# Expert weights of a gMLP and mixture-of-experts layer loaded in transfers of 4 MB instead of 2 MB

## The chip, the cores and the metric

The kernel runs on one core of one Trainium2 chip. The metric is the device time of one execution in microseconds (us), as the median of the runs of a kernel. TensorE (PE in the profile) multiplies matrices from SBUF into PSUM; VectorE (DVE) and ScalarE (ACT) move and transform what lies between; SyncE (SP) issues every transfer here, and 16 DMA engines carry them.

## The reference, cut to what matters

One decoder layer on 256 tokens of 2048 features, all float32: a chunked gMLP mixer with a residual, then a mixture of 16 experts of which each token takes two, then a final RMSNorm.

```python
def mixer_gmlp(h, w_in, v_gain, w_s, b_s, w_out):
    z = jax.nn.gelu(h @ w_in)
    u, v = jnp.split(z, 2, axis=-1)
    v = rmsnorm(v, v_gain)
    ...
    return (u * sv.reshape(bsz, s, A_WIDTH)) @ w_out

def expert_block(args):
    xblk, e = args
    hid = jax.nn.silu(xblk @ w_gate[e]) * (xblk @ w_up[e])
    return hid @ w_down[e]

h = x
y = rmsnorm(h, norm_mix_g[0])
h = h + mixer_gmlp(y, ...)
y = rmsnorm(h, norm_ffn_g[0])
h = h + grouped_moe(y, router_w, router_b, moe_w_gate[0], moe_w_up[0], moe_w_down[0])
return rmsnorm(h, final_g)
```

Of an expert, w_gate and w_up are 2048 x 1024 and w_down is 1024 x 2048: 8 MB each in float32, 24 MB for an expert and about 403 million bytes for all sixteen.

## The kernel before, in words

The first part is the mixer. Its weights come in 1 MB transfers, are split by VectorE into a high and a low half (lines 595 and 597) and multiplied in three products each (lines 931 to 933). It ends about 292 us into the execution. Then the router picks the experts.

The second part works on **items**: one expert with up to 64 of its tokens. Here there are 16 items, one for each expert (192 transfers of expert weights over 12 for each item); the first 14 are written out on the queue that loads, the 15th is the one turn of a loop, the 16th is written out again. An item has 12 **steps**, each on one 2 MB block of weights, which the code calls a double: steps 1 to 8 are gate and up in turns (`gate_or_up`, line 1100, 8 products of 128x512), steps 9 to 12 are down (line 1156, 8 products). Between the steps TensorE does what belongs to the neighbouring items: it gathers the next item's token rows with a selection matrix (`gather`, line 1060), transposes them (line 1068), transposes the hidden activations after step 8 (line 1141) and scatters the last item's output back (line 1079), which VectorE adds to `acc` (line 818). Each step ends with an increment of the semaphore `step_done`.

A 2 MB block is 16 KB in each of 128 partitions: partition p holds 4 neighbouring rows of gate or up (rows 4p to 4p+3 of a group of 512), or 2 of down. There are ten slots of that size in a ring and, for the first item alone, an eleventh in `acc`. SyncE issues the loads in the order of the steps (line 342). The first eleven wait for the parts of the mixer that lie in the slot's memory; of the others, load number q (from 0) waits for `step_done` to reach q-10 up to q = 20 and q-9 from then on, that is, for the step that emptied its slot. The queue is in order: a load that waits holds up those behind it.

After step 8 of an item come the two silu halves (lines 528 and 529), the products of VectorE (lines 844 and 846), the transposes (line 1141) and the copy at line 531; only then can step 9 begin. After the last step come the scatter, the last norm and four stores of 512 KB.

## Time and profile before

| what | value |
|---|---|
| median of 3 runs | 1229.05 us (1227.3 to 4555.09) |
| the profiled execution, its own time | 1229.05 us |
| its span, first to last instruction | 1227.3 us |
| mean granted TensorE clock | 0.995 |
| PE busy, share of the span | 1145.6 us, 93% |
| DVE busy | 386.6 us, 32% |
| ACT busy | 118.7 us, 10% |
| bytes moved by the DMA engines, mean rate | 460.71 MB, 375 GB/s |
| chain that ended last | PE 57%, DMA 40% |

A busy share is a mean over the mixer and the items, which have different limits. The page also cuts the span into 40 equal slices of 30.7 us; the slices of the DMA rate show where the mixer ends. The 1.75 us between the span and the execution's own time lie outside the first and last instruction.

### The profile page before, as it was taken

How to read it: one execution, taken by the hardware profiler on the slowest of the kernel's cores; microseconds unless marked ns; L12 is line 12 of the kernel's file. 1: busy time of each engine (PE TensorE's matmuls, PEld its weight loads, DVE VectorE, ACT ScalarE, POOL GpSimd, SP SyncE). 2: the span in 40 equal slices, each digit the busy share in tenths (PEclk: the TensorE clock that was granted, in tenths of full speed). 3: DMA queues.
4: the chain of work that ended last, by engine and by line, in shares of the span. 5: the costliest groups of instructions: out<-in, count | busy, mean ns of one | idle time of the engine just before them, and what ended most of it. 6: DMA issues, size and time to landing. Idle time of an engine off the chain costs nothing.

```text
span 1227.3 us, 12163 instructions
## 1 busy us (share of the span) xinstructions
PE 1145.6 (93%) x5201; PEld 521.3 (42%) x5201; DVE 386.6 (32%) x581; ACT 118.7 (10%) x202; POOL 8.2 (1%) x24
## 2 busy tenths in 40 slices
PE   7999999999999999999998898898989898989876
PEld 6788888887333333333323232322222323222222
DVE  6867787776222111121111111111111111111113
ACT  1312002011020000000000000101000000000002
POOL 0200000000000000000000000000000000000000
PEclk9999999999999999999999999999999999999998
DMA  9866554597999999999999999999999999999994
GB/s 348 297 201 204 195 172 148 191 425 314 370 427 427 427 427 428 426 427 427 427 427 426 427 428 427 427 427 427 426 427 426 427 429 427 426 428 427 427 426 198
DMA packets 45280, 460.71 MB, mean 375 GB/s; under 512 B 5272, under 2 KB 6832, under 8 KB 20400
## 3 DMA queue, kind: packets, MB, share of 16 engines
q1 hardware_dynamic: 45232, 459.98, 90.7%
q8 instruction: 41, 0.67, 0.2%
q14 instruction: 7, 0.06, 0.0%
HBM read 457.86 MB, written 2.10 MB: 375 GB/s over the span
## 4 chain that ended last, share of the span: by engine, by line
PE 57%; DMA 40%; DVE 2%; ACT 1%; issue 0%; SPq 0%; DVEq 0%
DMA blocks<-in_moe_w_up 28%; PE bank L1100 17%; PE bank L1156 11%; PE bank L931 7%; DMA late_b<-in_moe_w_up 7%; PE bank L933 7%; PE bank L932 7%; DMA blocks<-in_moe_w_down 4%; PE bank L1060 3%; PE bank L1079 2%; PE bank L1068 2%; DVE y L827 1%; PE bank L976 1%; PE bank L905 0%; DMA blocks<-in_a_w_in 0%
## 5 line engine op out<-in xcount | busy, mean ns | idle before, releaser
L818 DVE TENSOR_TENSOR acc<-acc,bank 128x512 f32<-128x512 f32 x128 | 82.1, 684 | 443.9 <-PE bank L1079 443.9
L1100 PE MATMUL bank<-blocks,xg_a 128*64 128x512 f32 x832 | 189.5, 597 | 14.8 <-DMA blocks<-in_moe_w_gate 12.6
L1100 PE MATMUL bank<-blocks,xg_b 128*64 128x512 f32 x800 | 180.4, 596 | 16.4 <-DMA blocks<-in_moe_w_up 13.9
L1156 PE MATMUL bank<-blocks,sil 128*64 128x512 f32 x816 | 182.5, 596 | 11.4 <-DMA blocks<-in_moe_w_down 10.8
L597 DVE TENSOR_TENSOR w_lo<-blocks,w_hi 128x1024 fp32r<-128x1024 f32 x96 | 117.7, 1226 | 3.3
L1100 PEld LDWEIGHTS bank<-blocks,xg_a 128*64 128x64 f32 x832 | 56.8, 136 | 142.4 <-issue 114.2
L1100 PEld LDWEIGHTS bank<-blocks,xg_b 128*64 128x64 f32 x800 | 54.9, 137 | 137.7 <-issue 101.0
L1156 PEld LDWEIGHTS bank<-blocks,sil 128*64 128x64 f32 x816 | 56.1, 137 | 127.4 <-issue 100.2
L844 DVE TENSOR_TENSOR sil<-sil,bank 64x512 f32<-64x512 f32 x16 | 11.1, 691 | 280.0 <-ACT sil L528 280.0
L595 DVE CAST w_hi<-blocks 128x1024 fp32r<-128x1024 f32 x96 | 67.7, 706 | 62.3 <-PE bank L933 61.4
L931 PE MATMUL bank<-w_hi,act_first 128*128 128x512 f32 x192 | 77.1, 402 | 0.8 <-DVE act_first L612 0.8
L931 PE MATMUL bank<-w_hi,act_second 128*128 128x512 f32 x192 | 75.7, 394 | 0.7 <-DVE w_lo L597 0.7
L933 PE MATMUL bank<-w_hi,act_first 128*128 128x512 f32 x192 | 75.6, 394 | 0.0
L932 PE MATMUL bank<-w_lo,act_first 128*128 128x512 f32 x192 | 75.6, 394 | 0.0
L933 PE MATMUL bank<-w_hi,act_second 128*128 128x512 f32 x192 | 74.8, 390 | 0.0
L932 PE MATMUL bank<-w_lo,act_second 128*128 128x512 f32 x192 | 74.8, 389 | 0.0
L1079 PE MATMUL bank<-y,back 64*128 64x512 f32 x256 | 73.3, 641 | 0.0
L1060 PE MATMUL bank<-x,pick 128*64 128x512 f32 x256 | 61.2, 598 | 0.0
L522 ACT COPY back<-bank 128x256 f32<-128x256 f32 x16 | 6.0, 372 | 437.2 <-PE bank L1129 437.2
L1079 PEld LDWEIGHTS bank<-y,back 64*128 64x128 f32 x256 | 20.1, 184 | 52.1 <-issue 49.5
L931 PEld LDWEIGHTS bank<-w_hi,act_first 128*128 128x128 f32 x192 | 36.6, 191 | 9.0 <-issue 1.2
L933 PEld LDWEIGHTS bank<-w_hi,act_first 128*128 128x128 f32 x192 | 36.6, 191 | 7.9
(180 smaller groups left out, 725.5 us busy)
## 6 DMA issues: line engine op xcount, KB each, us to landing
blocks<-in_moe_w_gate SPq DMA_DIRECT2D x53, 2048.0 KB, 41.9
blocks<-in_moe_w_down SPq DMA_DIRECT2D x51, 2048.0 KB, 45.3
blocks<-in_moe_w_up SPq DMA_DIRECT2D x49, 2048.0 KB, 44.2
blocks<-in_a_w_in SPq DMA_DIRECT2D x31, 1024.0 KB, 5.5
late_b<-in_moe_w_up SPq DMA_DIRECT2D x14, 2048.0 KB, 43.7
late_a<-in_moe_w_gate SPq DMA_DIRECT2D x11, 2048.0 KB, 43.0
blocks<-in_a_w_out SPq DMA_DIRECT2D x16, 1024.0 KB, 5.2
late_a<-in_moe_w_down SPq DMA_DIRECT2D x7, 2048.0 KB, 45.3
```

The source lines that it names most:

```text
L595: V.tensor_copy(w_hi[:, k % 2, :], raw).then_inc(hi_split, 1)
L597: V.tensor_tensor(w_lo[:, k % 2, :], raw, w_hi[:, k % 2, :].bitcast(f32), ALU.subtract)\
L818: V.tensor_tensor(acc[:, b, cols], acc[:, b, cols], bank[5 + j % 3][:, :], ALU.add)\
L827: V.tensor_copy(x_row, bank[7][:, :]).then_inc(row_b_ready, 1)
L931: T.matmul(dst, hi, wh, start=(k == 0), stop=False)
L932: T.matmul(dst, hi, wl, start=False, stop=False)
L933: last = T.matmul(dst, lo, wh, start=False, stop=(k == KD - 1))
L1060: last = T.matmul(bank[6 + jj][h * TOK:(h + 1) * TOK, :], pick[:, b, :], x[:, b, c * BANK:(c + 1) * BANK], start=(b == 0), stop=(b == NB - 1))
L1068: last = T.transpose(bank[6 + jj][:, s * P:(s + 1) * P], every(4, x_row, s), ident[:, :])
L1079: T.matmul(bank[5 + j % 3][:, :], back[h * TOK:(h + 1) * TOK, b * P:(b + 1) * P], y[h * TOK:(h + 1) * TOK, jj, :], start=True, stop=True). ...
L1100: ins = T.matmul(bank[c][at:at + TOK, :], xg(unit // 2 * 4 + s), slot(r)[:, s * F + c * BANK:s * F + (c + 1) * BANK], start=(unit < 2 and ...
L1156: ins = T.matmul(bank[2 + c // 2][at:at + TOK, :], hidden, slot(r)[:, s * D + c * BANK:s * D + (c + 1) * BANK], start=(j == 0 and s == 0), ...
```

## The change

Of the ten slots of 16 KB per partition, five pairs of 32 KB are made (`QUADS`), and for this the two late buffers become one (`late`). Partition p now holds 8 neighbouring rows of gate or up and 4 of down, so that the 32 KB of a partition are one run in memory. An item has six such blocks, called quads: gate, up, gate, up, down, down, and its 12 steps use half a quad each: gate, gate, up, up, gate, gate, up, up, then down four times. The first eleven loads stay 2 MB, with the waits they had; then come the first two halves of item 2, the twelfth half of item 1 (in this order), and from there quads, each after the step that empties the second half of its pair. The last two steps of the last item are loaded as halves again. The token rows are gathered and scaled in the order of the new rows (`columns_of`, `row_gain`, whose own load of 8 KB is added to the mixer's part), and the transposes of the hidden activations take every fourth column instead of every second. The numbers of products, copies and steps stay.

```diff
+    PAIRS = 5
+    ITEM_QUADS = 6
...
-        late_a = sb("late_a", [P, 2 * HALF])
+        late = sb("late", [P, 2, 2 * HALF])
         acc = sb("acc", [P, NB, D])
-        late_b = sb("late_b", [P, 2 * HALF])
...
-        gate_v = w_gate[0].rearrange("e (j p s) c -> p e j (s c)", p=P, s=4)
-        up_v = w_up[0].rearrange("e (j p s) c -> p e j (s c)", p=P, s=4)
-        down_v = w_down[0].rearrange("e (j p s) c -> p e j (s c)", p=P, s=2)
+        gate_v = w_gate[0].rearrange("e (j p s) c -> p e j (s c)", p=P, s=8)
+        up_v = w_up[0].rearrange("e (j p s) c -> p e j (s c)", p=P, s=8)
+        down_v = w_down[0].rearrange("e (j p s) c -> p e j (s c)", p=P, s=4)
...
-        HOMES = [blocks[:, 4, :], blocks[:, 5, :], blocks[:, 7, :], blocks[:, 0, :], blocks[:, 1, :], late_a[:, :],
-                 blocks[:, 2, :], blocks[:, 3, :], late_b[:, :], blocks[:, 6, :], early_acc]
...
-        LOOP_SLOT = [slot_at(PLAIN * ITEM_DOUBLES + w) for w in (0, 1, 2, 3, 4, 5, 0, 1, 6, 7, 8, 9)]
-        LOOP_FREE = [6 - 12, 7 - 12, 4 - 12, 5 - 12, 6 - 12, 7 - 12, 0, 1, 8 - 12, 9 - 12, 10 - 12, 11 - 12]
-        LAST_SLOT = [LOOP_SLOT[w] for w in (2, 3, 4, 5, 6, 7, 8, 9, 10, 11, 2, 3)]
-        LAST_FREE = [2 - 12, 3 - 12, 4 - 12, 5 - 12, 6 - 12, 7 - 12, 8 - 12, 9 - 12, 10 - 12, 11 - 12, 0, 1]
-        BEFORE_LOOP = [len([q for q in range(PLAIN * ITEM_DOUBLES) if slot_at(q) == r]) for r in range(SLOTS)]
+        QUADS = [blocks[:, 4:6, :], blocks[:, 0:2, :], blocks[:, 2:4, :], late[:, :, :], blocks[:, 6:8, :]]
+        SINGLES = [(0, 0), (0, 1), (4, 1), (1, 0), (1, 1), (3, 0), (2, 0), (2, 1), (3, 1), (4, 0)]
+        FIRST_HOME = [QUADS[r][:, h, :] for r, h in SINGLES] + [early_acc, QUADS[4][:, 1, :]]
+        FIRST_LOAD = [(single_loaded[q], 16) for q in range(SLOTS + 1)] + [(single_loaded[2], 32)]
+        SECOND_LOAD = [(single_loaded[0], 32), (single_loaded[1], 32)]
+
+        def quad_at(n):
+
+            return n % PAIRS
+
+        LOOP_START = (PLAIN - 1) * ITEM_QUADS
+        LOOP_QUAD = [quad_at(LOOP_START + w) for w in (0, 1, 2, 0, 3, 4)]
+        LOOP_FREE = [7 - 12, 5 - 12, 7 - 12, 1, 9 - 12, 11 - 12]
+        LAST_QUAD = [LOOP_QUAD[w] for w in (1, 2, 3, 4, 5, 1)]
+        LAST_FREE = [3 - 12, 5 - 12, 7 - 12, 9 - 12, 11 - 12, 1]
+        BEFORE_LOOP = [len([n for n in range(1, LOOP_START) if quad_at(n) == r]) for r in range(PAIRS)]
...
+            def source(expert, w):
+                return (gate_v, up_v)[w % 2][:, expert, w // 2, :] if w < 4 else down_v[:, expert, w - 4, :]
+
+            def load_half(expert, unit, dst, loaded):
+                h = unit % 2
+                src = source(expert, unit // 2)
+                if isinstance(expert, int):
+                    sp.dma_start(dst, src[:, h * 2 * HALF:(h + 1) * 2 * HALF]).then_inc(loaded, 16)
                 else:
-                    src = down_v[:, expert, unit - GU, :]
-                dst = slot(r)
+                    sp.dma_start(dst.unsqueeze(1), src[:, :, h * 2 * HALF:(h + 1) * 2 * HALF]).then_inc(loaded, 16)
+
+            def load_quad(expert, w, r, loaded):
+                dst = QUADS[r].rearrange("p h n -> p (h n)")
                 if not isinstance(expert, int):
                     dst = dst.unsqueeze(1)
-                sp.dma_start(dst, src).then_inc(loaded, 16)
-
-            for q in range(PLAIN * ITEM_DOUBLES):
-                if q > SLOTS:
-
-                    sp.wait_ge(step_done, q - SLOTS + (1 if q > 2 * SLOTS else 0))
-                elif q == 1:
+                sp.dma_start(dst, source(expert, w)).then_inc(loaded, 16)
+
+            for q in range(SLOTS + 1):
+                if q == 1:
...
+                load_half(0, q, FIRST_HOME[q], FIRST_LOAD[q][0])
+
+            for unit in range(2):
+
+                sp.wait_ge(step_done, unit + 1)
+                load_half(1, unit, slot_of(1, unit), SECOND_LOAD[unit][0])
+
+            sp.wait_ge(step_done, 3)
+            load_half(0, SLOTS + 1, FIRST_HOME[SLOTS + 1], FIRST_LOAD[SLOTS + 1][0])
+            for n in range(1, LOOP_START):
+
+                sp.wait_ge(step_done, (5, 8, 9, 12)[n - 1] if n < PAIRS else 2 * (n - PAIRS + 1) + ITEM_DOUBLES)
+                load_quad(n // ITEM_QUADS + 1, n % ITEM_QUADS, quad_at(n), quad_loaded[quad_at(n)])
...
-                for unit in range(ITEM_DOUBLES):
-                    sp.wait_ge(step_done, i * ITEM_DOUBLES + (LOOP_FREE[unit] + 1))
-                    load_double(expert, unit, slot_of(i, unit), load_of(i, unit)[0])
+                for w in range(ITEM_QUADS):
+                    sp.wait_ge(step_done, i * ITEM_DOUBLES + (LOOP_FREE[w] + 1))
+                    load_quad(expert, w, quad_of(i, w), quad_load(i, w)[0])
 
             expert = expert_of(last_item)
-            for unit in range(ITEM_DOUBLES):
-                sp.wait_ge(step_done, last_item * ITEM_DOUBLES + (LAST_FREE[unit] + 1))
-                load_double(expert, unit, slot_of(last_item, unit, last=True), double_loaded[LAST_SLOT[unit]])
+            for w in range(ITEM_QUADS - 1):
+                sp.wait_ge(step_done, last_item * ITEM_DOUBLES + (LAST_FREE[w] + 1))
+                load_quad(expert, w, LAST_QUAD[w], quad_loaded[LAST_QUAD[w]])
+            sp.wait_ge(step_done, last_item * ITEM_DOUBLES + (LAST_FREE[ITEM_QUADS - 1] + 1))
+            for unit in range(ITEM_DOUBLES - 2, ITEM_DOUBLES):
+                load_half(expert, unit, slot_of(last_item, unit, last=True), load_of(last_item, unit, last=True)[0])
 
...
-                gain = ffn_gain[:, 8 * g:8 * g + 8].rearrange("p (h s) -> p s h", h=2)
+                gain = row_gain[:, 8 * g:8 * g + 8].rearrange("p (h s) -> p s h", h=2)
...
+            def columns_of(cols, h):
+                return cols.rearrange("p (n h s) -> p n h s", h=2, s=4)[:, :, h, :]
             def gather(jj):
                 for b in range(NB):
                     for h in range(2):
-                        c = 2 * jj + h
                         last = T.matmul(bank[6 + jj][h * TOK:(h + 1) * TOK, :], pick[:, b, :],
-                                        x[:, b, c * BANK:(c + 1) * BANK], start=(b == 0), stop=(b == NB - 1))
+                                        columns_of(x[:, b, jj * PIECE:(jj + 1) * PIECE], h),
+                                        start=(b == 0), stop=(b == NB - 1))
                 last.then_inc(gathered, 1)
...
-                    r = slot_of(i, unit, last)
+                    weights = slot_of(i, unit, last)
                     pe.wait_ge(*load_of(i, unit, last))
                     for s in range(4):
                         for c in range(2):
-                            at = TOK * ((unit + c) % 2)
-                            ins = T.matmul(bank[c][at:at + TOK, :], xg(unit // 2 * 4 + s),
-                                            slot(r)[:, s * F + c * BANK:s * F + (c + 1) * BANK],
-                                            start=(unit < 2 and s == 0), stop=(unit >= GU - 2 and s == 3))
+                            at = TOK * ((unit // 2 + c) % 2)
+                            ins = T.matmul(bank[c][at:at + TOK, :], xg(unit // 4 * 8 + unit % 2 * 4 + s),
+                                            weights[:, s * F + c * BANK:s * F + (c + 1) * BANK],
+                                            start=(unit in (0, 2) and s == 0), stop=(unit in (GU - 3, GU - 1) and s == 3))
                     ins.then_inc(step_done, 1)
...
-                                      every(2, hid[:, f // 2 * SEQ:(f // 2 + 1) * SEQ], f % 2), ident[:, :])
+                                      every(4, hid[:, :], f), ident[:, :])
```

The queue of SyncE around the first steps, before (names: `late_a`, `late_b` and `acc` are slots outside `blocks`; a 128x4096 transfer is 2 MB). This is the end of the first eleven loads and the six behind them:

```order
L342 DMA late_b<-in_moe_w_down 128x4096 [waits tile_used]
L342 DMA blocks<-in_moe_w_down 128x4096 [waits quarters_done]
L342 DMA acc<-in_moe_w_down 128x4096 [waits sq_v_done]
L342 DMA blocks<-in_moe_w_down 128x4096 [waits step_done]
L342 DMA blocks<-in_moe_w_gate 128x4096 [waits step_done]
L342 DMA blocks<-in_moe_w_up 128x4096 [waits step_done]
L342 DMA blocks<-in_moe_w_gate 128x4096 [waits step_done]
L342 DMA blocks<-in_moe_w_up 128x4096 [waits step_done]
L342 DMA late_a<-in_moe_w_gate 128x4096 [waits step_done]
```

The same place in the changed kernel (a 128x8192 transfer is 4 MB):

```order
L360 DMA late<-in_moe_w_down 128x4096 [waits tile_used]
L360 DMA blocks<-in_moe_w_down 128x4096 [waits quarters_done]
L360 DMA acc<-in_moe_w_down 128x4096 [waits sq_v_done]
L360 DMA blocks<-in_moe_w_gate 128x4096 [waits step_done] x2
L360 DMA blocks<-in_moe_w_down 128x4096 [waits step_done]
L368 DMA blocks<-in_moe_w_up 128x8192 [waits step_done]
L368 DMA blocks<-in_moe_w_gate 128x8192 [waits step_done]
L368 DMA late<-in_moe_w_up 128x8192 [waits step_done]
L368 DMA blocks<-in_moe_w_down 128x8192 [waits step_done] x2
```

The twelfth half of the first item moved behind two halves of the second item, and from there one 4 MB transfer stands where two of 2 MB stood.

The end of the same queue, the loads of the last item and what follows them, in the changed kernel:

```order
L368 DMA blocks<-in_moe_w_gate 128x8192
L368 DMA blocks<-in_moe_w_up 128x8192 [waits step_done]
L368 ISA [waits step_done]
L368 DMA late<-in_moe_w_gate 128x8192
L368 DMA blocks<-in_moe_w_up 128x8192 [waits step_done]
L368 DMA blocks<-in_moe_w_down 128x8192 [waits step_done]
L362 DMA blocks<-in_moe_w_down 128x4096 [waits step_done]
L362 ISA
L362 DMA blocks<-in_moe_w_down 128x4096
L424 DMA blocks<-in_final_g 128x2048 [waits step_done]
L430 DMA out<-acc 128x1024 [waits out_ready] x4
```

Five quads stand where ten loads of 2 MB stood; the last two steps keep a transfer of 2 MB each, and the final gain's load and the four stores come behind them as before.

## Rows read from the trace of the kernel before

**Rows 1.** the page, parts 1 and 2: busy time, and the rate in 40 slices.

```profile
PE 1145.6 (93%) x5201; PEld 521.3 (42%) x5201; DVE 386.6 (32%) x581; ACT 118.7 (10%) x202; POOL 8.2 (1%) x24
...
GB/s 348 297 201 204 195 172 148 191 425 314 370 427 427 427 427 428 426 427 427 427 427 426 427 428 427 427 427 427 426 427 426 427 429 427 426 428 427 427 426 198
```

**Rows 2.** stretches: PE, PEld, DVE, ACT, POOL busy us, PEclk, DMA share, GB/s.

```profile
10.00:28.00 18.00, 18.00 (x79) 14.65 (x80) 12.92 (x17) 1.86 (x3) 0.00 (x0) 1.00 1.03 409
284.00:292.00 8.00, 7.99 (x38) 6.37 (x37) 5.44 (x7) 0.00 (x0) 0.00 (x0) 1.00 0.40 137
312.00:318.00 6.00, 6.00 (x30) 2.19 (x28) 2.80 (x9) 0.00 (x0) 0.00 (x0) 1.00 0.94 366
318.00:324.00 6.00, 6.00 (x30) 2.01 (x28) 0.01 (x1) 0.00 (x0) 0.00 (x0) 1.00 0.96 370
360.00:600.00 240.00, 238.79 (x1090) 79.01 (x1088) 42.92 (x76) 16.17 (x30) 0.00 (x0) 1.00 1.01 427
660.00:1100.00 440.00, 396.50 (x1770) 127.56 (x1768) 70.92 (x130) 28.67 (x53) 0.00 (x0) 1.00 1.01 427
```

**Rows 3.** chain of waits, two neighbouring items: start us, us, what.

```profile
965.86 44.16 DMA blocks<-in_moe_w_up
...
1024.71 44.55 DMA blocks<-in_moe_w_up
```

**Rows 4.** DMA issues of the span: count, KB each, median us to landing.

```profile
blocks<-in_moe_w_gate SPq DMA_DIRECT2D x53, 2048.0 KB, 41.9
```

**Rows 5.** timeline of PE, item 2: start us, us, line, operation, tiles, count.

```profile
357.02 3.60 PE L1100 MATMUL bank<-blocks,xg_a 128*64 128x512 f32 x16
...
382.93 1.94 PE L1060 MATMUL bank<-x,pick 128*64 128x512 f32 x8
...
409.38 3.60 PE L1100 MATMUL bank<-blocks,xg_a 128*64 128x512 f32 x16
```

**Rows 6.** timeline of the DMA queue of SP around the first steps.

```profile
287.89 0.33 SPq L342 DMA_DIRECT2D blocks<-in_moe_w_up  x1
...
310.54 0.33 SPq L342 DMA_DIRECT2D blocks<-in_moe_w_down  x1
315.69 0.33 SPq L342 DMA_DIRECT2D blocks<-in_moe_w_gate  x1
319.95 0.33 SPq L342 DMA_DIRECT2D blocks<-in_moe_w_up  x1
...
326.81 0.33 SPq L342 DMA_DIRECT2D blocks<-in_moe_w_up  x1
...
339.36 0.33 SPq L342 DMA_DIRECT2D blocks<-in_moe_w_gate  x1
346.93 0.33 SPq L342 DMA_DIRECT2D late_b<-in_moe_w_up  x1
```

**Rows 7.** timeline of PE, last item, step 8 to the scatter.

```profile
1188.13 3.65 PE L1100 MATMUL bank<-blocks,xg_b 128*64 128x512 f32 x16 [1.24 <-DMA blocks<-in_moe_w_up]
1193.89 0.74 PE L1141 MATMUL bank<-ident,sil 128*128 128x128 f32 x4 [2.11 <-DVE sil L846]
1195.31 5.35 PE L1156 MATMUL bank<-late_a,sil 128*64 128x512 f32 x16 [0.68 <-ACT sil L531]
1200.49 7.04 PE L1156 MATMUL bank<-blocks,sil 128*64 128x512 f32 x32
1207.74 3.65 PE L1156 MATMUL bank<-blocks,sil 128*64 128x512 f32 x16 [0.21 <-DMA blocks<-in_moe_w_down]
1211.33 5.52 PE L1079 MATMUL bank<-y,back 64*128 64x512 f32 x16
```

**Rows 8.** a stretch of 5 us in that place, columns as in Rows 2.

```profile
1195.00:1200.00 5.00, 4.69 (x14) 1.46 (x16) 0.00 (x0) 0.26 (x1) 0.00 (x0) 0.66 1.00 426
```

**Rows 9.** weight loads by line: duration ns min/median/max, first and last start us.

```profile
L905 PEld LDWEIGHTS bank<-ident,x x32: 138/140/231, 4.8 to 31.1; 128*128 128x128 f32 x32
```

**Rows 10.** the same for the transposes of the hidden activations.

```profile
L1141 PEld LDWEIGHTS bank<-ident,sil x64: 194/209/216, 341.4 to 1194.2; 128*128 128x128 f32 x64
```

More of the change, by code:

```diff
@@ L1094, in gate_or_up @@
                 def gate_or_up(unit):
-                    r = slot_of(i, unit, last)
+                    weights = slot_of(i, unit, last)
                     pe.wait_ge(*load_of(i, unit, last))
@@ L1147, in item @@
                 for unit in range(GU, ITEM_DOUBLES):
[L1148 removed]
+                    weights, j = slot_of(i, unit, last), unit - GU
                     pe.wait_ge(*load_of(i, unit, last))
```

56 lines of the change are left out of this document (32 added, 24 removed).

## The prediction, made before the changed kernel had run

> **What bounds the kernel now.** I read the page's two lines of slices first. TensorE is busy 93% of the span [rows 1], which alone would make it the bound, but the rate of the DMA engines tells another story: from the twelfth slice of 30.7 us to the last but one it stands at 426 to 429 GB/s without a break [rows 1], and the long stretches 360 to 600 and 660 to 1100 us read 427 both, at a DMA share of 1.01 [rows 2]. TensorE had 238.79 of 240 us to do in the first of them and 396.50 of 440 in the second [rows 2]. So the items have two regimes with one and the same transfer rate. At first TensorE lives from eleven blocks loaded ahead: an item takes it 52.35 us (357.02 to 409.38 [rows 5]). When the reserve is eaten, an item takes what its 24 MB take: 58.85 us from one item to the next (965.86 to 1024.71 [rows 3]), 4.90 us for each 2 MB. The transfers are queued, issued about 42 us ahead of their landing [rows 4], and never stop. The time is therefore: the start of the unbroken stream, plus bytes over rate, plus what TensorE and the norm do behind the last landing. TensorE counts only at the two ends, as long as its item stays under 58.85 us. The change touches all three terms.
>
> **The rate.** The stream carries 192 blocks of 2 MB less the 11 loaded early. In the changed kernel five of the 181 are still 2 MB (two halves of item 2, one of item 1, two of the last item) and 176 go as 88 quads. Two stretches of before carry the same kind of load in runs of different length: runs of 4 KB at 409 GB/s (10 to 28 us) and runs of 16 KB at 427 [rows 2]. Over 16 engines 409 GB/s is 65,536 B in 160.2 ns, one run of 4 KB for each engine; 4.904 us for 2 MB, 8 runs of 16 KB for each engine, is 613.0 ns for one. The line through both is 0.03685 ns for a byte plus 9.3 ns for a run. On that line a run of 32 KB takes 1216.7 ns where two of 16 KB take 1226.0. A quad is 8 such runs for each engine, so it gains 74 ns, and 88 quads gain **6.5 us**; the rate would read about 430 GB/s. Bounds: no gain at all, if a run of 32 KB is cut in two on its way or the 9.3 ns is of another origin; and 13 us, the whole 9.3 ns on each of the 1408 runs of 16 KB that an engine carries here. I take the line's value, as the same unit changes by a factor of 4 between its two rows and by 2 here.
>
> The Trainium skill, DMA: Bandwidth & Descriptors, Bandwidth, puts the fixed overhead of a packet at about 3 cycles, which at its fabric clock of 850 MHz is 3.5 ns; an estimate from that page would gain 2.5 us in place of 6.5. The traces' two rates speak for the larger figure.
>
> **The start of the stream.** Before, the load behind step 1 is issued at 310.54 us, the next behind steps 2 and 3 at 315.69 and 319.95, then one behind every step [rows 6]. A load that is issued into an empty queue is worth a start 1.5 us later: the one of 287.89 [rows 6] has by 292 moved 137 GB/s x 8 us = 1.10 MB [rows 2], 2.56 us at full rate, so it stands as if begun at 289.4. By that measure the first three loads run 312.0 to 316.9, 317.2 to 322.1 and 322.1 to 327.0, in both kernels; the dents of 366 and 370 GB/s from 312 to 324 us [rows 2] are this hand-over. Before, the fourth and fifth wait ready. After the change the next issue is quad 1, which needs both halves of its pair and waits for step 5, at 326.81; it counts from 328.3, 1.3 us of idle DMA, and ends at 338.1. Quad 2 waits for step 8, at 339.36; it counts from 340.9, 2.8 us idle, and ends at 350.7. Quad 3 is issued behind step 9 at 346.93 [rows 6], in time, and from there a quad is issued every 2 steps of TensorE (8.7 us on the mean) against 9.8 us of transfer, so that the queue only grows. **+4.1 us**, between 2.8 (quad 1 just in time) and 5.5. None of these loads is late for TensorE: quad 1 feeds the steps from 366 us on. Later the five pairs hold as many bytes as the ten slots. A quad is issued at the latest when both halves are used, some 8 to 17 us after it landed, and the engines come to its successor 39 us after that landing. I cost this at nothing; the cover is the three quads between. At the seam to the loop the fourth quad waits for step 2 of its own item and holds up two others on SP; two quads are in flight then (about 12 us of work left), so this too is hidden.
>
> **The end.** Before, step 8 of the last item begins with its landing at 1188.13, and the hidden stage follows: transposes at 1193.89, step 9 at 1195.31, steps 10 and 11 from 1200.49, over at 1207.53, and step 12 at 1207.74 with the last landing [rows 7]. TensorE and the stream arrive together there, within 0.2 us. After the change steps 7 and 8 come in one quad, which lands where step 8's block landed, but has two steps of work: 7.04 us [rows 7] in place of 3.65. Steps 9 to 11 have no slack to make it up, so step 12 starts 3.4 us later less 0.2: **+3.2 us**. Bounds: +1.5, when the 5.35 us of step 9 shrink to 3.65 (the granted clock fell from its upper level of 2.4 GHz, a mean of 0.66 in those 5 us [rows 8], after TensorE had waited for silu), and +5 when more of it runs at the lower level. The rest of the end is the same work.
>
> **What else is moved.** The gather now reads its moving operand as runs of 4 floats with 4 left out, where it read 512 in a row. 16 of its instructions cost an item 2 x 1.9 us [rows 5]. The nearest row of a stride is a weight load: 138 to 140 ns contiguous [rows 9], 209 with every second float [rows 10], a factor of 1.5. With that factor on the gather an item takes TensorE 1.9 us more, 54.3, still under 58.85; at the start it would move the first steps by 1 to 3 us. I take 0, since every touched group of four is used whole, and keep +3. The transposes at line 1141 go from every second to every fourth column; every second is already at the slow 209 ns, and all but the last item's lie under the stream, so I cost this at nothing. The load of `row_gain`, 8 KB among the mixer's transfers, and the exchange of gate and up are hidden in the same way.
>
> The Trainium skill, SBUF — State Buffer, Door 1: The DMA port swizzle, has lines of 16 bytes of which two or more accesses run at full bandwidth. By it the gather costs nothing more, and the weight load with every second float should not either; that one took 209 ns, so the rule does not settle the matter here.
>
> **Sum**: 4.1 - 6.5 + 3.2 = +0.8 us on the profiled execution's 1229.05 us (span 1227.3 and 1.75 around it), which is also the median of the runs shown: **1229.8 us**, no change that can be measured; 2% (24.6 us) is about what a measurement of this kernel can tell from none.
>
> **Rivals.**
> - *The longer runs bring nothing* (the change doesn't do what it is said to do). Then the stream still reads 427 GB/s and the ends remain: 1229.05 + 7.3 = 1236.4 us. For it: the trace has no run over 16 KB, and a line through two points is met by both whatever the cause. Chance 0.13.
> - *The gather becomes the bound* (slower). If the moving operand with a stride is read at the rate of the strided weight load, 128 columns in 209 ns, 512 columns take 836 ns and the 16 instructions 13.4 us instead of 3.8: TensorE's item is 52.35 + 9.6 = 62.0 us and over the stream's. It decides from the point where the gather takes over 10.3 us an item, 2.7 times what it does. From 306.9 us: 15 x 62.0 + 48 for the last item without a gather + 17.6 behind it = 1302 us. Against it: whole groups of four are read. Chance 0.06.
> - *The stream slows with the longer pitch* (slower). Neighbouring partitions read at addresses 32 KB apart where they were 16 KB apart. If that costs as much as runs of 4 KB do, 409 GB/s, 88 quads (369 MB) take 902 in place of 864 us: 1229.05 + 38 + 7.3 = 1275 us. It decides within this measurement from 419 GB/s on. Against it: the 4 KB runs, also 16 KB apart, lie on a plain line with the others. Chance 0.05. The Trainium skill, DMA: Bandwidth & Descriptors, Latency and other measured facts, has rates that fall with row pitches of 512 KiB and more; no run here shows any such pitch.
> - *The stream gains over 2%*: 32 us less of 864, 444 GB/s. The line's own limit without any cost of a run is 434. Chance 0.02.
>
> **The numbers.** My forecast has 0.74. Its own range goes from 1229.05 - 13 + 2.8 + 1.5 = 1220 to 1229.05 + 0 + 5.5 + 5 + 3 = 1242, and that holds the first rival too. The two have 0.87, the three others are outside, and some of the 0.87 goes to misjudged ends: 1220 to 1242 for 8 in 10. Faster by over 2%: 0.02; slower: 0.06 + 0.05 = 0.11; within 2%: the rest, 0.87.
>
> **What would show it.** Rate: 430 GB/s from 400 to 1100 us and an item period of 58.4 us. Start: idle DMA near 327 and 339 us, about 4 us together. End: step 12 of the last item about 3 us behind its landing. The gather's instruction at 592 ns. Wrong if the rate stays at 427 or falls, if gaps appear in the stream behind 400 us, or if TensorE's item exceeds the stream's.

## The result

| | before | changed |
|---|---|---|
| median, 22 runs each | 1228.78 us | 1226.36 us |
| lowest and highest | 1227.21 to 4555.09 | 1223.15 to 1229.64 |
| ratio, 95% interval | | 0.9983, 0.9977 to 0.9988 |
| the profiled execution, its own time and span | 1229.05, 1227.3 us | 1226.38, 1224.6 us |
| mean granted TensorE clock | 0.995 | 0.987 |

The change makes the kernel 2.4 us faster, 0.2% with an interval clear of 1. One run of the kernel before took 4555.09 us; the next longest took 1229.22, and the ratio leaves that one out. The forecast was 0.8 us slower, and no change that can be told at 2%. The time lies in the range, and it is indeed the same within 2%, but the direction is not the one forecast: the three terms nearly cancelled, and an error of 3 us in them was enough to turn the sign.

The page of the changed kernel, parts 1 and 2, beside [rows 1]:

```profile
PE 1148.5 (94%) x5201; PEld 527.1 (43%) x5201; DVE 386.1 (32%) x581; ACT 118.6 (10%) x202; POOL 8.7 (1%) x24
...
PEclk9999999999999999999999999999999999999998
DMA  9856544597999999999999999999999999999993
GB/s 347 303 201 202 199 171 146 190 426 311 374 389 434 430 429 433 430 434 428 432 431 430 431 432 433 430 429 432 432 432 431 429 430 435 432 431 428 431 427 157
```

The long stretch reads 428 to 435 GB/s where it read 426 to 429. Three more views answer to the groups shown ahead of the prediction. The early stretches, with columns as in [rows 2]:

```profile
324.00:330.00 6.00, 6.00 (x32) 1.88 (x30) 0.00 (x0) 0.00 (x0) 0.00 (x0) 1.00 1.00 385
330.00:336.00 6.00, 6.00 (x30) 2.01 (x31) 0.00 (x0) 2.24 (x3) 0.00 (x0) 1.00 1.00 431
336.00:342.00 6.00, 5.63 (x31) 2.35 (x27) 2.13 (x4) 1.53 (x3) 0.00 (x0) 1.00 0.74 268
342.00:348.00 6.00, 6.00 (x30) 2.45 (x32) 2.18 (x6) 0.24 (x1) 0.00 (x0) 1.00 0.99 426
360.00:600.00 240.00, 236.13 (x1076) 78.22 (x1076) 42.92 (x76) 16.15 (x30) 0.00 (x0) 1.00 1.00 431
660.00:1100.00 440.00, 401.81 (x1784) 132.78 (x1782) 70.62 (x129) 29.43 (x54) 0.00 (x0) 0.98 1.00 431
```

The queue of SyncE in the same place, beside [rows 6]; the row of 309.97 holds the loads behind steps 1 and 2:

```profile
309.97 5.48 SPq L360 DMA_DIRECT2D blocks<-in_moe_w_gate  x2
319.38 0.33 SPq L360 DMA_DIRECT2D blocks<-in_moe_w_down  x1
326.25 0.33 SPq L368 DMA_DIRECT2D blocks<-in_moe_w_up  x1
338.79 0.33 SPq L368 DMA_DIRECT2D blocks<-in_moe_w_gate  x1
346.36 0.33 SPq L368 DMA_DIRECT2D late<-in_moe_w_up  x1
```

And the last item on TensorE, beside [rows 7] (steps 7 and 8, hidden transposes, steps 9 to 12, scatter):

```profile
1182.50 8.79 PE L1142 MATMUL bank<-blocks,xg_b 128*64 128x512 f32 x32 [2.27 <-DMA blocks<-in_moe_w_up]
1193.39 0.74 PE L1183 MATMUL bank<-ident,sil 128*128 128x128 f32 x4 [2.11 <-DVE sil L884]
1194.81 13.95 PE L1198 MATMUL bank<-blocks,sil 128*64 128x512 f32 x64 [0.68 <-ACT sil L569]
1208.69 5.53 PE L1121 MATMUL bank<-y,back 64*128 64x512 f32 x16
```

What the reader is to see: the first quad is issued at 326.25 and the second at 338.79, and the stretches 324 to 330 and 336 to 342 us fall to 385 and 268 GB/s. Steps 7 and 8 of the last item start together when their pair lands, at 1182.50; from there TensorE does not wait for a landing any more, where before it waited for the last one at 1207.74 [rows 7].

**Where the time went, by these rows.** The same byte of the stream, the end of step 8's weights, lands (is all there in SBUF) at 1188.13 before [rows 7] and at 1182.50 now: 5.63 us earlier. Of that, 0.57 us lie ahead of the items (the load behind step 1 is issued at 309.97 in place of 310.54 [rows 6]; in another profile of the kernel before it is issued at 307.82, so this is chance). The stream's rate gives 8.4 us: 87 of the 88 quads, 365 MB, lie ahead of that landing, at 426.85 GB/s before and 431.1 now (the experiments have the rows). What is left over is the cost of the start, 8.4 + 0.57 - 5.63 = 3.4 us. A count of bytes agrees: in the 140 us behind the issue at 310.54 or 309.97 the engines moved 58.70 MB before and 57.89 MB now, 2.5 and 5.7 us short of the two rates, so the start costs 3.2 us by this count. From that landing to the scatter TensorE takes 26.19 us where it took 23.20: 3.0 us lost at the end. 0.57 + 8.4 - 3.4 - 3.0 makes 2.6 us, and the spans differ by 2.7.

The 3.0 us are the balance of two differences, and both have to do with TensorE's clock. Steps 7 and 8 take 8.79 us behind their landing where step 8 alone took 3.65, 5.1 us more; then steps 9 to 12 take 13.88 us to the scatter where they took 16.02 [rows 7], 2.1 us less, since step 9 does not run at the lower level here. In another profile of the changed kernel (x5 below) both parts run at the upper level:

```profile
1180.92 7.09 PE L1142 MATMUL bank<-blocks,xg_b 128*64 128x512 f32 x32 [1.44 <-DMA blocks<-in_moe_w_up]
1191.54 13.95 PE L1198 MATMUL bank<-blocks,sil 128*64 128x512 f32 x64 [0.68 <-ACT sil L569]
1205.42 5.53 PE L1121 MATMUL bank<-y,back 64*128 64x512 f32 x16
```

From the landing to the scatter that is 24.50 us, 1.3 more than before. So the end costs 1.3 or 3.0 us from one execution to the next.

### The profile page after: what moved, and what is told of

Its sections match the earlier page's. It is cut to its first block, busy times and chain, and to the rows that moved or that the text cites. A ratio compares the mean times of both kernels' runs of the same rounds, so it can differ in the third digit from the quotient of the medians.

```text
span 1224.6 us, 12049 instructions
## 1 busy us (share of the span) xinstructions
PE 1148.5 (94%) x5201; PEld 527.1 (43%) x5201; DVE 386.1 (32%) x581; ACT 118.6 (10%) x202; POOL 8.7 (1%) x24
## 4 chain that ended last, share of the span: by engine, by line
PE 61%; DMA 36%; DVE 1%; ACT 1%; issue 0%; DVEq 0%; SPq 0%
PE bank L1142 25%; DMA blocks<-in_moe_w_gate 23%; DMA blocks<-in_moe_w_up 10%; PE bank L969 7%; PE bank L971 7%; PE bank L970 7%; PE bank L1198 6%; PE bank L1121 3%; PE bank L1101 2%; DMA late<-in_moe_w_gate 2%; DMA late<-in_moe_w_up 2%; PE bank L1110 1%; PE bank L1014 1%; PE bank L943 1%; DMA blocks<-in_a_w_in 0%
## 5 line engine op out<-in xcount | busy, mean ns | idle before, releaser
L1142 PE MATMUL bank<-blocks,xg_a 128*64 128x512 f32 x832 | 199.7, 624 | 24.5 <-DMA blocks<-in_moe_w_gate 22.3
L1198 PE MATMUL bank<-blocks,sil 128*64 128x512 f32 x864 | 190.6, 595 | 13.2 <-DMA blocks<-in_moe_w_down 12.5
L1142 PE MATMUL bank<-blocks,xg_b 128*64 128x512 f32 x752 | 167.9, 599 | 5.9 <-DMA blocks<-in_moe_w_up 4.4
L1142 PEld LDWEIGHTS bank<-blocks,xg_a 128*64 128x64 f32 x832 | 60.1, 142 | 157.6 <-issue 148.3
L1198 PEld LDWEIGHTS bank<-blocks,sil 128*64 128x64 f32 x864 | 60.1, 137 | 133.6 <-issue 110.8
L1142 PE MATMUL bank<-late,xg_b 128*64 128x512 f32 x272 | 60.1, 594 | 0.7 <-DMA late<-in_moe_w_up 0.4
L1142 PE MATMUL bank<-late,xg_a 128*64 128x512 f32 x192 | 43.8, 598 | 5.6 <-DMA late<-in_moe_w_gate 5.3
```

The costliest lines, as they stand in the source:

```text
L1142: ins = T.matmul(bank[c][at:at + TOK, :], xg(unit // 4 * 8 + unit % 2 * 4 + s), weights[:, s * F + c * BANK:s * F + (c + 1) * BANK], start ...
L1198: ins = T.matmul(bank[2 + c // 2][at:at + TOK, :], hidden, weights[:, s * D + c * BANK:s * D + (c + 1) * BANK], start=(j == 0 and s == 0), ...
```

## The experiments

Sixteen kernels ran, in sets that share runs of the kernel before. The edits below are against the changed kernel, except for x12 to x14 and x16, which are against the kernel before. The ratio is to the kernel before in the same set, with its 95% interval. The kernel before had medians of 1229.24 us beside x1 to x4, 1229.04 beside x5 to x8, 1228.63 beside x9 to x11, 1228.95 beside x12 to x14 and 1228.6 beside x15, so medians from different sets compare only to some tenths of a us. "Items" is the time from the issue of the load behind step 1 to the last scatter in the one profile of each kernel, which leaves the mixer's chance out. The kernels with the old slots read 900.8 to 902.0 there (before, x12, x13, x16), so it has a chance of about 1 us of its own.

| kernel | median us | ratio | items us | GB/s, 400 to 1180 us |
|---|---|---|---|---|
| before | 1228.78 | | 900.8 | 426.85 |
| changed | 1226.36 | 0.9983 (0.9977 to 0.9988) | 898.7 | 431.1 |
| x1 halves at the start | 1225.46 | 0.9962 (0.9947 to 0.9977) | 897.4 | 431.1 |
| x2 halves at the end | 1223.95 | 0.9956 (0.9942 to 0.9970) | 897.3 | 430.9 |
| x3 quads in runs of 16 KB | 1232.3 | 1.0033 (1.0020 to 1.0045) | 903.9 | 427.7 |
| x4 quads in runs of 8 KB | 1244.61 | 1.0134 (1.0114 to 1.0153) | 917.8 | 421.3 |
| x5 changed, again | 1224.29 | 0.9971 (0.9959 to 0.9983) | 897.2 | 430.9 |
| x6 halves at both ends | 1223.29 | 0.9952 (0.9938 to 0.9965) | 895.5 | 430.8 |
| x7 the same, products without use | 1222.46 | 0.9950 (0.9936 to 0.9964) | 895.0 | 430.8 |
| x8 quads as two halves of the partitions | 2129.66 | 1.7328 (1.7302 to 1.7355) | | 209 |
| x9 every quad as two halves | 1229.28 | 1.0007 (0.9998 to 1.0016) | 902.9 | 427.7 |
| x10 x7 with eight quads in halves | 1220.86 | 0.9940 (0.9926 to 0.9953) | 893.7 | 430.9 |
| x11 x10 with steps 5 and 6 in halves | 1220.64 | 0.9938 (0.9925 to 0.9952) | 894.5 | 430.8 |
| x12 before, again | 1227.35 | 0.9993 (0.9982 to 1.0003) | 901.3 | 426.9 |
| x13 before, gate gate up up | 1228.54 | 0.9998 (0.9988 to 1.0007) | 902.0 | 426.9 |
| x14 before, loads issued in pairs | 1231.34 | 1.0022 (1.0012 to 1.0032) | 904.1 | 426.9 |
| x15 x9 with the old row order | 1230.53 | 1.0017 (1.0007 to 1.0027) | 902.9 | 427.7 |
| x16 before, late slots in one buffer | 1229.27 (one run) | | 901.8 | 426.9 |

**What a run costs: x3 and x4.** Quads in shorter runs. x3 takes the old row order and, with it, the old gather, gains and hidden transposes. x4 changes the loads alone and leaves out the new order of the rows for the products, so that they meet the wrong rows and its output is not the layer's; the bytes and instructions are the same.

```diff
+                src = ((gate_q, up_q)[w % 2] if w < 4 else down_q)[:, expert, j:j + 4, :]   # x4: s=2, down s=1
-        gate_v = w_gate[0].rearrange("e (j p s) c -> p e j (s c)", p=P, s=8)
+        gate_v = w_gate[0].rearrange("e (j p s) c -> p e j (s c)", p=P, s=4)   # x3, with two j in one transfer
```

> The changed kernel, but with the row order of the kernel before (4p+s and 2p+s), so that a quad is one transfer of 4 MB in runs of 16 KB, two for each partition; gather, gains and hidden transposes are those of before. Theory A (a run costs 9 to 12 ns beside its bytes): the rate falls to 427 or 428 GB/s, an item to 58.85 us, and the time is 6.5 to 7.5 us over the changed kernel, 1233 to 1234. Theory B (a transfer, not a run, carries the cost: its completion packets and its hand-over): the rate stays at 431 and the time at 1226.4.

> The changed kernel, but a quad's transfer of 4 MB goes in runs of 8 KB, four for each partition; weight rows then lie in another order than the products take them (same bytes, same instructions). Theory A: 32 runs for each engine and quad in place of 8, 24 x 9.3 ns = 223 ns a quad (12 ns: 288): about 421 GB/s, and 88 quads make 20 us (25), 1246 to 1251. Theory B (cost of a transfer): 1226.4.

The bytes moved from 400 to 1180 us, in the part on DMA of that stretch (packets, MB, mean rate), of the changed kernel, of x3 and of x4:

```profile
DMA packets 11549, 336.25 MB, mean 431 GB/s; under 512 B 1274, under 2 KB 1274, under 8 KB 1274
```

```profile
DMA packets 21629, 333.62 MB, mean 428 GB/s; under 512 B 1266, under 2 KB 1266, under 8 KB 1266
```

```profile
DMA packets 41338, 328.63 MB, mean 421 GB/s; under 512 B 1248, under 2 KB 1248, under 8 KB 1248
```

At the same transfer of 4 MB the runs alone change, and the engines move 431.1, 427.7 and 421.3 GB/s (MB over 780 us). Over 16 engines that is 1216 ns for a run of 32 KB, 612.9 for one of 16 KB and 311.1 for one of 8 KB. The steps between them, 301.8 and 603, are nearly as 1 to 2, so a line goes through all three; the two shorter runs give 0.03684 ns for a byte and **9.3 ns for a run**, the forecast's value. The two longer runs give 9.6 ns, so the value is good to some tenths of a ns. Theory A holds in x3 and x4 in rate; in time both came out about 1 us below what it asked for (1232.3 us for 1233 to 1234, and 1244.6 for 1246 to 1251). Of the changed kernel's gain, 369 MB x (1/427.7 - 1/431.1) = 6.8 us come from the longer runs.

The Trainium skill, DMA: Bandwidth & Descriptors, Bandwidth, has a fixed overhead of about 3 cycles for a packet, which is 3.5 ns at its clock of 850 MHz. The three rates of this case have 9.3 ns for a run, and the measurement decides.

**The rest of the rate: x9, x12 to x16.** The kernel before has runs of 16 KB, too, and yet not 427.7 but 426.85 GB/s:

```profile
DMA packets 22857, 332.94 MB, mean 427 GB/s; under 512 B 2536, under 2 KB 2536, under 8 KB 2536
```

The first suspicion was the number of transfers.

```diff
-                sp.dma_start(dst, source(expert, w)).then_inc(loaded, 16)
+                load_half(expert, 2 * w, QUADS[r][:, 0, :], loaded)          # x9, and x15 with s=4
+                load_half(expert, 2 * w + 1, QUADS[r][:, 1, :], second)
```

> The changed kernel with its waits on SyncE, pairs and row order, but every quad goes as two transfers of 2 MB in runs of 16 KB, issued behind the same wait, and TensorE waits for its own half. Theory A (run 9.3 ns, transfer 22 ns for each engine): the mean rate is that of the kernel before, 426.9 GB/s, 2.0 us of stream more than with quads in runs of 16 KB (427.8) and 8.2 more than the changed kernel; the end has its halves and gains 3.0: 1231.6. Theory B (the number of transfers costs nothing; 427.8 against 426.9 was chance or the changed layout): rate 427.8, 1229.6.

```profile
DMA packets 22897, 333.60 MB, mean 428 GB/s; under 512 B 2536, under 2 KB 2536, under 8 KB 2536
```

Theory B: twice the transfers run at the same rate as in x3, and the time is 1229.3 us where it said 1229.6. x9 and x3 differ in the row order too; x15 below has that of x3 and moved 333.61 MB against 333.62, so a transfer of 2 MB costs no more than half of one of 4 MB here. Then the differences that remained, one at a time:

> The kernel before once more, for its mean rate between 400 and 1180 us, which was 426.85 GB/s in its one profile. Theory A (the 0.8 GB/s under the runs with 16 KB in pairs is a property of its loads): 426.9 again. Theory B (chance between executions): anything from 426.5 to 428.

```diff
-                    src = (gate_v, up_v)[unit % 2][:, expert, unit // 2, :]
+                    src = (gate_v, up_v)[unit // 2 % 2][:, expert, unit // 4 * 2 + unit % 2, :]   # x13
```

> The kernel before, but the steps go gate, gate, up, up as in the changed kernel; transfers of 2 MB in runs of 16 KB, each behind its own wait, row order as before. Theory A (loads that follow one another in one weight tensor run 0.2% faster than loads in turns from two): 427.7 GB/s and 1.7 us under the kernel before. Theory B (it is the issue in pairs or the place of the slots): 426.9 and no change. Theory C, the changed order of steps alters TensorE's part: none expected, the products are the same.

```diff
-                    sp.wait_ge(step_done, q - SLOTS + (1 if q > 2 * SLOTS else 0))
+                    last = q + 1 - q % 2                                                          # x14
+                    sp.wait_ge(step_done, last - SLOTS + (1 if last > 2 * SLOTS else 0))
```

> The kernel before, but loads 12 and on are issued in pairs behind the later wait of the two, gate and up in turns as before. Theory B: two transfers issued back to back run 0.2% faster in the mean: 427.7 GB/s from 400 us on, and against it the pairs' idle DMA at the start (2 to 3 us lost): 1 us over the kernel before. Theory A (the order of the tensors): 426.9, and the start's 2 to 3 us are lost in full: 1231 to 1232.

> The run with every quad as two transfers of 2 MB, now with the row order of the kernel before (4p+s): a transfer is the same 2 MB of a weight tensor, in 128 neighbouring runs of 16 KB, as in the kernel before. What it still has of the changed kernel is the pairs' place in SBUF and the issue in pairs. Theory D (the place in SBUF makes the 0.2%): 427.7 GB/s from 400 to 1180 us. Theory E (two causes: quads in one transfer save 22 ns a transfer, and in x9 the runs of 16 KB at a distance of 32 KB save as much): 426.9 GB/s. By the ends and the rate 1229.3 with D, 1231 with E.

```diff
-        late_a = sb("late_a", [P, 2 * HALF])
+        late = sb("late", [P, 2, 2 * HALF])                                                      # x16
```

> The kernel before with its two late slots in one buffer ahead of acc, as the changed kernel has them; order, waits and transfers as before. Theory D1 (the gap of 16 KB that acc makes between the two slots, or what is written beside it, costs the 0.2% of rate): 427.7 GB/s from 400 to 1180 us. Theory D2 (it is the order in which loads walk through the slots, which stays): 426.9.

The same line of x15, then of x16:

```profile
DMA packets 22902, 333.61 MB, mean 428 GB/s; under 512 B 2540, under 2 KB 2540, under 8 KB 2540
```

```profile
DMA packets 22859, 332.96 MB, mean 427 GB/s; under 512 B 2537, under 2 KB 2537, under 8 KB 2537
```

x12, x13 and x14 moved 332.97 to 332.99 MB in that stretch, x16 332.96: four profiles within 0.05 MB of the 332.94 of before. So it is no chance, and none of these alone: the order of the tensors, the issue in pairs, the place of the late slots. x15 has the transfers, runs and row order of before and still moves 333.61 MB. What it keeps of the changed kernel and no single edit tried is the order in which the loads walk through the slots in SBUF (neighbouring slots one after the other), or two of the edits together. **What makes these 0.8 GB/s stays open**; that they come with the changed kernel's slots is what the runs show. They are worth 369 MB x (1/426.9 - 1/427.7) = 1.6 us. x14 also prices nearly the same start by itself: loads in pairs on the old kernel cost 2.4 us (1231.34 against 1228.95 of its set) with the rate unchanged, and in its profile step 8's weights land 880.94 us behind the issue of the load behind step 1, where the two profiles of the kernel before have 877.59 and 878.09. x15 lies between the 1229.3 and the 1231 of its two theories. Its time does not decide between them, nearer to 1231 as it is; its rate does, and so do its items, 902.9 us as in x9.

**The start: x1, and x10 later.**

```diff
+            for unit, step in ((2, 4), (3, 5), (6, 6), (4, 7), (5, 8), (7, 9), (8, 10), (9, 12)):
+                sp.wait_ge(step_done, step)
+                load_half(1, unit, slot_of(1, unit), early_loaded[unit])
```

> The changed kernel, but the first four quads (steps 3 to 10 of item 2) come as eight transfers of 2 MB, each issued when its own half is free (steps 4, 5, 6, 7, 8, 9, 10 and 12 of item 1). Theory A (the idle DMA near 327 and 337 us is lost for good, 2.9 us by the bytes moved; the eight shorter runs give back 0.4): 2.5 us under the changed kernel's 1226.4, so 1223.9, and the stretch 336 to 342 us reads about 427 GB/s where the changed kernel has 268. Theory B (the early gaps are made up later, because the slots and TensorE set the pace until 580 us): no change, 1226.4. Theory C, my forecast's term of 4.1 us: 1222.7.

Two stretches of x1, then the second of them in the changed kernel, columns as in [rows 2]:

```profile
336.00:342.00 6.00, 6.00 (x32) 2.49 (x28) 1.69 (x3) 1.18 (x2) 0.00 (x0) 1.00 1.01 434
360.00:380.00 20.00, 20.00 (x90) 6.02 (x88) 5.14 (x8) 0.00 (x0) 0.00 (x0) 1.00 1.00 409
```

```profile
360.00:380.00 20.00, 20.00 (x90) 6.14 (x90) 5.14 (x8) 0.00 (x0) 0.00 (x0) 1.00 1.01 435
```

The idle DMA at 337 us is gone, 434 GB/s for 268. But from 360 to 380 us the stream drops to 409 where the changed kernel has 435: being ahead, it has used up the free slots and waits for the next pair. Steps 7 and 8 of the last item land 871.16 us behind the issue of the load behind step 1, where the two profiles of the changed kernel have 872.53 and 872.73 (x5): 1.4 to 1.6 us are won and not 2.5. The median fell by 0.9 us, but the repeat x5 lies lower still, so the time decides nothing here. Neither A nor B as written: what closing the first gap wins is kept in part, and a second gap opens. With eight quads in halves (x10) that one should close too.

> The kernel with halves at both ends and the products without use, but now the first eight quads come as halves, each issued when its own half is free. Theory A (with four, the stream is 3.6 us ahead at 350 us and stands still near 379 us because the next pair is free only as a pair): the stretch 360 to 380 us reads 428 GB/s or more where the others have 412 to 415, and the time falls by 1 us, to 1221.5. Theory B (it stands still there because a slot of any size is missing, as TensorE frees no faster): 412 to 415 stay, 1222.5.

```profile
360.00:380.00 20.00, 20.00 (x90) 6.00 (x88) 5.14 (x8) 0.00 (x0) 0.00 (x0) 1.00 1.00 426
```

426 GB/s, close to the 428 of theory A and not the 412 to 415 of theory B; 1220.86 us against 1222.46 of x7, and 893.7 us of items against 895.0. The two slots of a pair come free 4 us apart, and that is what the stream waited for.

**The end: x2, x6, x7, x11.**

```diff
-            for w in range(ITEM_QUADS - 1):
+            for w in range(3):
...
+            for unit in range(6, 10):
+                sp.wait_ge(step_done, last_item * ITEM_DOUBLES + (LAST_FREE[unit // 2] + 1))
+                load_half(expert, unit, slot_of(last_item, unit, last=True), load_of(last_item, unit, last=True)[0])
```

> The changed kernel, but steps 7 to 10 of the last item are loaded as four transfers of 2 MB, so that all the steps from the seventh on are halves. Theory A (TensorE has two steps of work behind the landing of the pair 7 and 8, and no slack until the end): step 9 starts as early as silu lets it, step 12 starts with the last landing again: 3.0 us under the changed kernel, 1223.4. Theory B (the granted clock, which fell behind the waits in the last item, costs the 3 us, not the order): gain of 1.7 us at most, 1224.7 or more, and TensorE's products of 8 instructions pairs at 5.35 us stay in the last item.

TensorE in the last item of x2:

```profile
1180.30 7.09 PE L1148 MATMUL bank<-blocks,xg_b 128*64 128x512 f32 x32
...
1190.92 15.41 PE L1204 MATMUL bank<-blocks,sil 128*64 128x512 f32 x64 [0.68 <-ACT sil L575]
1206.26 5.52 PE L1127 MATMUL bank<-y,back 64*128 64x512 f32 x16
```

Steps 7 and 8 run without a wait, in 7.09 us, and step 9 starts at 1190.92 in place of 1194.81. The median is 2.4 us down. But the end does not hang on a landing: steps 9 to 12 take 15.41 us with no wait inside, 1.46 more than the 13.95 of the changed kernel, and the granted clock of the stretch 1190 to 1195 us is 0.66:

```profile
1190.00:1195.00 5.00, 4.33 (x15) 1.33 (x15) 0.00 (x0) 0.59 (x1) 0.00 (x0) 0.66 0.99 421
```

Step 9 ran partly at the lower level this time. Theory A expected step 12 to start with the last landing again, and it doesn't. The last wait for a landing, of 2.63 us, now stands ahead of step 1 of the last item, and from there the time is TensorE's. How much x2 gains is not settled: beside the first profile of the changed kernel its items are 1.4 us shorter, beside the second, x5, they are equal (897.3 and 897.2), and the median is 0.3 us under that of x5.

> Halves at the start (first four quads) and at the end (steps 7 to 12 of the last item). Theory A, the two ends lie in series and don't cover one another: 2.0 us from the start, as the stream in that run was 2 us ahead from 410 us on (2.1 of the 4.1 us won by 350 us were lost again near 379 us, where it had no free pair to go to), and 2.4 us from the end: 1222.0. Theory B, TensorE's own chain from the landing of the fifth and sixth step's pair to the end (14 us of steps, the silu stage and 15.4 us of steps) takes the place of the stream: nothing from the second edit beyond the first, 1224.

x6 has 895.5 us of items, 3.2 under the changed kernel's first profile and 1.7 under that of x5, and a median of 1223.29, 1.0 under the changed kernel in the same set (x5) and 3.1 under its 22 runs. It lies between the 1222.0 of theory A and the 1224 of theory B. The repeat of the changed kernel shows why medians of five runs are weak here:

> The changed kernel once more, beside the others of this set. Both theories: 1226.4, between 1225 and 1228, and 0.998 of the kernel before. If it comes out over 1 us elsewhere, differences of 1 to 2 us between sets say nothing.

It came out at 1224.3, outside its 1225 to 1228. In that profile steps 7 and 8 took 7.09 us and not the 8.79 of the first one. So whether TensorE is at its lower level there changes from execution to execution, and the time goes with it: of the 29 runs of the changed kernel, the ten with a mean granted clock of 0.990 or 0.991 took 1223.12 to 1226.05 us, and the nineteen with 0.982 to 0.989 took 1225.74 to 1229.64. Other causes of the spread were not looked for.

```diff
                 gate_or_up(7)
+                if last:
+                    keep_warm(6, 16)
```

> The kernel with halves at both ends, and in the last item 16 products of 128x128 without use behind step 8 and 4 behind the hidden transposes, so that TensorE does not stand still while silu runs. Theory A: step 9 then runs at the upper clock level, its 8 products take 3.65 us in place of 5.35, steps 9 to 12 take 13.95 in place of 15.6, and the time falls by 0.7 to 1.7 us (0.7 if the last landing sets the end first): 1220.5 to 1221.5. Theory B, the clock falls for another reason than the standing still: no change against the kernel with halves at both ends, about 1222.

Step 9 to 12 of x6 and then the last item of x7, where line 944 are the products without use:

```profile
1190.31 15.41 PE L1210 MATMUL bank<-blocks,sil 128*64 128x512 f32 x64 [0.68 <-ACT sil L581]
```

```profile
1178.61 7.09 PE L1154 MATMUL bank<-blocks,xg_b 128*64 128x512 f32 x32
1185.63 3.84 PE L944 MATMUL bank<-ident 128*128 128x128 f32 x32
...
1190.77 13.95 PE L1214 MATMUL bank<-blocks,sil 128*64 128x512 f32 x64
1204.65 5.52 PE L1133 MATMUL bank<-y,back 64*128 64x512 f32 x16
```

The 15.41 us of steps 9 to 12 become 13.95 as theory A said, so it was the standing still that had brought the clock down. But the time is not won. The products without use go on longer than silu does: the hidden transposes start 3.60 us behind the end of step 8 where they started 2.10 us behind it in x6. From the start of step 7 to the scatter x7 takes 26.04 us and x6 25.95. The median fell by 0.8 us, to 1222.46, where theory A asked for 1220.5 to 1221.5; the intervals of x6 and x7 overlap, and the items' 0.5 us were won ahead of step 7, where nothing was changed.

> As the run with eight quads in halves, and steps 5 and 6 of the last item as halves too. Theory A (with the end in halves from step 7 on, TensorE's chain from the landing of steps 5 and 6 sets the end, about 0.9 us behind what the last landing asks for): 0.9 us under that run, with a wait for a landing before step 12 in the trace; 1220.6. Theory B (last landing sets it already): no change.

x11 changed nothing (1220.64 against 1220.86 us), and no wait for a landing came back ahead of step 12. The last such wait, 2.63 us, stands ahead of step 1 of the last item in x10 and x11 alike, and so one more split load behind it frees nothing. Theory A missed, and of theory B only the time came: the last landing does not set the end. x10 and x11 beat both kernels, by 0.6% against before and by about 0.4% against the change.

**A transfer over half the partitions: x8.**

```diff
+                sp.dma_start(dst[0:P // 2], src[0:P // 2]).then_inc(loaded, 16)
+                sp.dma_start(dst[P // 2:P], src[P // 2:P]).then_inc(lower, 16)
```

> The changed kernel, but each quad goes as two transfers of 2 MB, one for partitions 0 to 63 and one for 64 to 127, so that the runs stay 32 KB and the transfers are as many as before. Theory A (run: 9.3 ns; transfer: 22 ns by the difference of 427.8 and 426.9 GB/s between 4 MB and 2 MB in runs of 16 KB): the rate falls from 431 to 430 GB/s and the time rises by 88 x 22 ns = 1.9 us, to 1228. Theory B (the number of transfers costs nothing; the run alone is what the change won): 1226.4. Theory C (64 partitions reach fewer of the 16 engines or of their ways into SBUF): the rate falls by far more, 400 GB/s or less.

```profile
600.00:900.00 300.00, 163.21 (x602) 54.44 (x600) 24.50 (x45) 10.34 (x19) 0.00 (x0) 0.76 1.01 209
```

Theory C, and far beyond its 400: 209 GB/s, half, at a DMA share of 1.01. All 16 engines are counted as busy, so the same bytes hold them twice as long. So it says nothing on the number of transfers, for which x9 was made.

The Trainium skill, SBUF — State Buffer, Door 1: The DMA port swizzle, states that the DMA rate depends on how many of 16 ports the partitions reach, and by its table partitions 0 to 63 reach 8 of them. By that rule half the rate is what such a transfer gets, and the trace agrees with 209 GB/s where the changed kernel has 431.

## Why the prediction was wrong

- **What bounds the kernel**: right. One unbroken stream sets the middle, and x3 and x4 move the time by nearly what they move the rate.
- **The rate, -6.5 us: the term that failed.** It measured 8.4 us, and that alone turns +0.8 into -1.1. The cost of a run was right: 9.3 ns, borne out at three lengths and worth 6.8 us. What was missing is a part that has nothing to do with the length of a run: 426.85 GB/s of before against 427.7 with the changed kernel's slots, 1.6 us. Its cause stays open. That the 9.3 ns came out so well is in part luck. The forecast took the old rate from one pair of items, 58.85 us [rows 3], which is 613.0 ns for a run, just what x3 measured in the changed kernel's slots (612.9). Over 780 us the kernel before has 614.1, and with it the same line gives 8.9 ns and a gain of 6.3 us. So a longer stretch would not have shown the missing part either.
- **The start, +4.1 us: somewhat too large**, 3.2 to 3.4 by the rows. The quads were issued where the forecast had them (326.25 and 338.79 against 326.81 and 339.36 [rows 6], both 0.57 earlier with the rest). Why a little less was lost than the idle stretches it added up was not tried.
- **The end, +3.2 us: the size right by luck**, 3.0 us in the profile. The forecast had it from two steps of work behind step 8's landing, with step 9 as slow as before. In the profile steps 7 and 8 were slow themselves, 8.79 us for the 7.04 forecast, and step 9 was not. x5, with both at the upper level, lost 1.3 us, near the bound of 1.5 that the forecast gave for this; x1, slow in step 9 alone, took 26.20 us from the landing to the scatter, 3.0 more than before, as worked out. What was forecast as one value has two, by the clock of the execution.
- **The gather, 0**: right. Its instruction takes 592 ns with the stride, as it did without; the first row is of before.

```profile
L1060 PE MATMUL bank<-x,pick x256: 592/592/644, 302.4 to 1133.7; 128*64 128x512 f32 x128
L1101 PE MATMUL bank<-x,pick x256: 592/592/644, 301.9 to 1132.4; 128*64 128x512 f32 x128
```

- **The rivals.** Longer runs that bring nothing: out, by the 3.4 GB/s between x3 and the changed kernel. The gather as the bound: out, by the rows above. A stream slowed by the longer pitch: out, x9 and x15 have the same rate at a distance of 32 and of 16 KB. A gain over 2%: out.
- **The sum.** Terms of -8.4, +3.4 and +3.0 give -2.0 us, the medians -2.4. The start is what the others leave over, so only the count of bytes is a test of it. At 0.8 us the forecast stood nearer to zero than the terms' own errors, and the direction was open; the text gave it as one value and no chance for either side of zero.

## What to carry to other kernels

A stream of transfers that never stops is priced by its mean rate over hundreds of microseconds, not by one period; the cost of a run can then be estimated from two stretches with runs of different length. A layout changes more than the one property it was changed for, and here the rest was worth 1.6 of 8.4 us. Doubling the grain of a ring costs at both ends, where the ring is empty or nearly used up, and most of what it won in the middle can be kept by loading in the small grain there: -2.4 us became -7.8 us against the kernel before (x10). When such a gap is closed, look at once for the next one, as it may have only moved. Compare with a repeat of the base in the same set: a gain of 1 to 2 us, as in x1 and x2, does not stand out from the spread of the changed kernel's own runs.

## What the runs showed of the hardware

- A transfer of 2 MB over 64 partitions, alternating with one over the other 64, halves the rate: 209 GB/s in place of 431, and 1.73 times the kernel's time (x8).
- Behind some of the longer waits for a pair TensorE runs at a lower granted clock. Steps of an item in the changed kernel, in its chain of waits:

```profile
625.95 5.35 PE bank L1142 x16
...
632.36 3.58 PE bank L1142 x16
```

  The first 16 instructions, behind the wait for their pair, take 5.35 us in place of 3.58 to 3.65. In the stretch from 660 to 1100 us the granted clock is 0.98 where it was 1.00 [rows 2]; under the stream that costs nothing, but in the last item it does:

```profile
1180.00:1185.00 5.00, 2.73 (x8) 0.72 (x8) 0.00 (x0) 0.37 (x1) 0.00 (x0) 0.76 0.99 426
1185.00:1190.00 5.00, 5.00 (x24) 1.76 (x22) 0.00 (x0) 0.00 (x0) 0.00 (x0) 0.90 0.96 410
```

  Steps 7 and 8 of the last item lie in these 10 us, behind a wait of 2.27 us, and take 8.79 us; x5 waited 1.44 us there, x2 not at all, and both took 7.09. TensorE was at its upper level of 2.4 GHz before the wait and at the lower of 1.2 for part of the stretch behind it. Much the same wait does not always do this: behind the 2.11 us of silu step 9 ran in part at the lower level in before, x2 and x6, and not in the changed kernel and x5.
